# A recurrence level as 32 by 32 products at their own partitions, with two plain copies

**Profile.** One profiled execution on the slowest core, in us unless ns is written; L12 is line 12 of the kernel. 1 busy time (PEld: TensorE's weight loads), 2 busy tenths in 40 slices (PEclk: granted clock), 3 DMA queues, 4 the chain that ended last, 5 costly groups with the idle time before them and its releaser, 6 DMA issues. The chain is left out here.

```text
span 2430.1 us, 37175 instructions
## 1 busy us (share of the span) xinstructions
PE 2325.2 (96%) x14722; PEld 2194.7 (90%) x14722; DVE 1209.0 (50%) x2110; ACT 703.6 (29%) x1428; POOL 642.8 (26%) x725
## 2 busy tenths in 40 slices
PE   6989999999999999979999998989999999999997
PEld 5989999999999999868879898979899899898896
DVE  4115599999990677345543455154233233232335
ACT  5223421212212132344444323243122122121222
POOL 2443541212321777400001221242121212121213
PEclk8999999999999999999999999999999999999999
DMA  4342132323223643432216533231111111111104
GB/s 157 110 110 79 51 95 78 102 81 98 85 98 123 179 115 108 122 108 78 70 39 192 167 113 101 79 122 53 52 35 51 36 50 39 47 48 39 52 17 155
DMA packets 208951, 214.64 MB, mean 88 GB/s; under 512 B 32624, under 2 KB 190064, under 8 KB 208816
## 3 DMA queue, kind: packets, MB, share of 16 engines
q1 hardware_dynamic: 208816, 212.80, 28.1%
HBM read 153.34 MB, written 59.43 MB: 88 GB/s over the span
## 5 line engine op out<-in xcount | busy, mean ns | idle before, releaser
L250 POOL TENSOR_TENSOR w_lo<-w_raw,w_hi 128x2048 fp32r<-128x2048 f32 (+2 forms) x41 | 174.6, 4259 | 638.0 <-ACT w_hi L243 638.0
L2400 POOL TENSOR_TENSOR w_lo<-w_raw,w_hi 128x2048 fp32r<-128x2048 f32 x31 | 142.9, 4608 | 589.2 <-ACT w_hi L2424 589.2
L263 PE MATMUL ps<-f_hi,w_hi 128*128 128x384 f32 (+1 forms) x768 | 251.1, 327 | 2.4 <-POOL ff_u_lo L2396 2.4
L263 PE MATMUL ps<-f_hi,w_lo 128*128 128x384 f32 (+1 forms) x768 | 251.2, 327 | 0.0
L263 PE MATMUL ps<-f_lo,w_hi 128*128 128x384 f32 (+1 forms) x768 | 250.8, 327 | 0.0
L263 PE MATMUL ps<-h_hi,w_lo 128*128 128x384 f32 (+1 forms) x768 | 250.5, 326 | 0.0
L263 PE MATMUL ps<-h_lo,w_hi 128*128 128x384 f32 (+1 forms) x768 | 250.3, 326 | 0.0
L263 PE MATMUL ps<-h_hi,w_hi 128*128 128x384 f32 (+1 forms) x768 | 250.3, 326 | 0.0
L599 ACT ACTIVATE b_stage<-ps 128x256 f32<-128x256 f32 (+4 forms) x203 | 84.8, 418 | 534.3 <-PE ps L263 534.3
L2477 DVE TENSOR_TENSOR big<-big,ps 128x512 f32<-128x512 f32 x144 | 98.9, 687 | 272.0 <-PE ps L263 272.0
L263 PE MATMUL ps<-w_hi,h_hi 128*128 128x256 f32 (+1 forms) x792 | 225.7, 285 | 8.2 <-PEq L295 4.3
(11 more groups left out here) (226 smaller groups left out, 5467.0 us busy)
## 6 DMA issues: line engine op xcount, KB each, us to landing
w_raw<-in_w_in SPq DMA_DIRECT2D x34, 1024.0 KB, 5.7
w_raw<-in_w_up SPq DMA_DIRECT2D x16, 1024.0 KB, 5.3
w_raw<-in_w_down SPq DMA_DIRECT2D x16, 1024.0 KB, 5.1
gm_gate<-d_gate SPq DMA_DIRECT2D x48, 192.0 KB, 2.5
d_gate<-gatef_stage SPq DMA_DIRECT2D x28, 192.0 KB, 3.5
gm_y_raw<-d_y SPq DMA_DIRECT2D x8, 576.0 KB, 5.4
n_x<-in_x_prompt SPq DMA_DIRECT2D x8, 512.0 KB, 5.1
w_raw<-in_w_mem_kv SPq DMA_DIRECT2D x4, 1024.0 KB, 6.1
```

The lines of the kernel that those rows point to most:

```text
L250: engine.tensor_tensor(g.w_lo[:, s, 0:size], g.w_raw[:, s, 0:size], g.w_hi[:, s, 0:size].bitcast(F32), ALU.subtract).then_inc(g.w_split, 1)
L263: last = pe.matmul(out, left(a, kk), right(b, kk), start=(kk == 0 and n == 0), stop=(kk == k - 1 and n == 2))
L2400: G.tensor_tensor(g.w_lo[:, slot, :], g.w_raw[:, slot, :], g.w_hi[:, slot, :].bitcast(F32), ALU.subtract).then_inc(g.w_split, 1)
```

**Old kernel.**

| what | value |
|---|---|
| time, median of 3 runs | 2435.95 us (2434.66 to 2440.51) |
| profiled execution, own time | 2431.93 us |
| its span in the profile | 2430.1 us |
| mean granted TensorE clock | 0.984 of full speed |
| TensorE busy | 2325.2 us (96%) |
| VectorE busy | 1209.0 us (50%) |
| ScalarE busy | 703.6 us (29%) |
| GpSimd busy | 642.8 us (26%) |

**Reference program.**

```python
def hgrn2_chunk(state, q, k, v, log_f):
    c = q.shape[1]
    b = jnp.cumsum(log_f, axis=1)
    causal = jnp.tril(jnp.ones((c, c), dtype=bool))[None, :, :, None, None]
    decay = jnp.exp(jnp.where(causal, b[:, :, None] - b[:, None, :], -jnp.inf))
    scores = jnp.einsum('btshd,bshd->bhts', q[:, :, None] * decay, k)
    o = jnp.einsum('bhts,bshv->bthv', scores, v) + jnp.einsum('bthd,bhdv->bthv', q * jnp.exp(b), state)
    b_end = b[:, -1]
    new_state = jnp.exp(b_end)[..., None] * state + jnp.einsum(
        'bshd,bshv->bhdv', k * jnp.exp(b_end[:, None] - b), v)
    return new_state, o
```

**Patch.** At block length 32 (and still at the last level), each pair of blocks has a product of its own, 32 by 32 for each head, written to the PSUM partitions that its keys have in `smat`, all six heads in one bank. Two plain copies, one for each pair of blocks, move them to `smat`. In the sample tile, length 32 is the last level and takes the same single product and copy as before.

```diff
+def apart(i, s):
+
+    return 2 * s == rows(i) or s % 32 == 0
...
-                    lv += 1 if pos == len(levels(i)) - 1 else 2
+                    lv += 1 if apart(i, levels(i)[pos]) else 2
...
-                if 2 * s == t:
-                    level_unit(range(B_HEADS), lambda bank, j, h: pe.matmul(
-                        bank[0:s, j * s:(j + 1) * s], k[:, h, 0:s], q[:, h, s:t], start=True, stop=True))
+                if apart(i, s):
+                    def make(bank, j, h):
+                        for k0 in range(0, t, 2 * s):
+                            last = pe.matmul(bank[k0:k0 + s, j * s:(j + 1) * s], k[:, h, k0:k0 + s],
+                                             q[:, h, k0 + s:k0 + 2 * s], start=True, stop=True)
+                        return last
+                    level_unit(range(B_HEADS), make)
                     return
...
-                if 2 * s == t:
+                if apart(i, s):
                     n = lv[0]
-                    bank = level_bank()[0:s, 0:B_HEADS * s].rearrange("p (h t) -> p h t", h=B_HEADS)
+                    bank = level_bank()[:, 0:B_HEADS * s].rearrange("p (h t) -> p h t", h=B_HEADS)
                     dve.wait_ge(lv_free, n)
-                    V.tensor_copy(smat[0:s, i % 2, :, s:t], bank).then_inc(lv_free, 1)
+                    for k0 in range(0, t, 2 * s):
+                        last = V.tensor_copy(smat[k0:k0 + s, i % 2, :, k0 + s:k0 + 2 * s], bank[k0:k0 + s])
+                    last.then_inc(lv_free, 1)
                     return
```

**Estimate beforehand.** TensorE was taken to bound the recurrence. The level at 1.00 us, perhaps 0.1 more, instead of 1.26 saves 0.15 to 0.26 us a tile, 1.2 to 2.1 us over eight tiles: 2434.7 us, between 2430.5 and 2439.5.

**Effect.** The kernel needs nearly the same time, 0.3% less.

The changed kernel takes 2428.43 us, the median of 11 runs, against 2436.21 us for the kernel before (also of 11; one of those runs took 11726.05 us and hardly moves the median): a ratio of 0.997 with a 95% interval of 0.9959 to 0.9981, so 4.6 to 10 us faster. The profiled execution took 2426.67 us, with a span of 2424.9 us; that of before had 2430.1, 5.2 us more. The mean granted TensorE clock was 0.983 of full speed, against 0.984.

The account below looks back on a forecast made before the run.

Parts of the forecast that it names:

- what bounds the stage: In the recurrence, TensorE sets the pace, busy 59.99 of 60 us with filler products; VectorE's savings behind it are hidden.
- VectorE and the banks add nothing: At block length 32, shorter copies free about 0.5 us a tile off the path; one fewer PSUM bank adds nothing.
- the price of the 24 small records: At block length 32 in each large tile, 24 records hold TensorE for 1.00 us, perhaps 0.1 more, against 1.26.
- the possibility: At block length 32, products at different columns overlap fully, giving back at most 10 us; faster by over 0.3%: 0.03.
- the saving: On TensorE at block length 32: 0.15 to 0.26 us a tile, 1.2 to 2.1 us over eight tiles.
- The rival by which it would be slower: At block length 32, a record at a new column position costs 0.105 us: 10 us slower, 2446 us; chance 0.04.

**Why the prediction was wrong.**

The prediction said next to no change: 2434.7 us, with a range that began at 2430.5, and 0.93 for a time within 0.3%. Measured were 2428.43 us, 0.32% faster, below the range.

**The main cause of the gain.** TensorE sets the pace of the recurrence, and the level of block length 32 now holds it for 0.50 us in each of eight tiles, instead of 1.26 in the first and about 1.34 in the others. In the first tile half of that comes from the smaller products: with all of them written to the same PSUM partitions, 0 to 31, the level took 0.88 us. The other half comes from the products of the two block pairs writing different PSUM partitions in turn, so that they run side by side. With 96 matmul records in place of 24 the alternating order held TensorE for 1.64 us and the kernel took 2439.38, against 2.85 us and 2449.41 with the block pairs in separate runs. That the records overlap is shown by these times; the part of TensorE in which they do isn't.

**Right: what bounds the stage.** The prediction held that TensorE sets the pace, filler work included, and that each microsecond saved on it counts. TensorE is busy for 59.93 of 60 us in the middle of the stage with the change too. Of the 5.8 us that the level gave back in eight tiles, 4.7 arrived in the stage (213.5 to 208.8).

**Right but for a fraction: VectorE and the banks add nothing.** The prediction put VectorE's shorter copies off the path, and one PSUM bank less at nothing. With the plain copies alone, and the full products and two banks kept, the kernel took 2437.86 us against 2437.23, and the stage 213.2 us, 0.3 less. With the whole change they don't add, they take: the levels behind the shortened one took 0.76 us longer, and three of them waited, 0.6 us in all, for the plain copies to free a bank. That part of VectorE's work is on the path.

**Wrong: the price of the 24 small records.** The step that failed was "Twelve products are 24 records, so I estimate 1.00 us": the time that the twelve small products of a tile hold TensorE. They held it for 0.50 us. Two errors lie in the step, one of kind and one of size.

- The estimate doubled the 0.50 us that twelve such records take in the 64-row tile. These have all products at one range of partitions and so could not show the overlap between two. It was worth 0.38 us a tile. The prediction named the possibility, but left it out of the sum, and gave 0.03 to a time more than 0.3% faster.
- The 0.50 us hold about 0.12 us of getting in and out, which a longer burst pays once. Another twelve at the same partitions cost 0.38 us, so without any overlap the level would have taken 0.88 us.

The prediction put the saving at 0.15 to 0.26 us a tile, 1.2 to 2.1 us in all. It was 0.66 us in the first tile (from the filler's last start before the level to the next start behind it, 1.43 us before and 0.77 after) and 0.73 to 0.74 in the others, 5.8 us in all.

**The rival by which it would be slower**, that a record at another partition costs as much as a full one, 0.105 us, is off by more than six times: it was 0.016 alternating, and 0.032 at one range.

**What is not settled.** The stage in the trace became 4.7 us shorter and the profiled executions differ by 5.2, but the medians by 7.8 in the first series of runs and by 6.6 when the same two kernels were timed again. With 5.2 us alone, 2431.0 us would have been measured, at the low end of the range; so that the time fell below the range hangs on about 2.6 us more, which the failed step doesn't explain. Each row is a kernel against the kernel before, timed in the same series; the stage of the kernel before is read from its one trace. A minus is faster.

| what was changed | stage, us | time, us (95% interval) |
|---|---|---|
| the change, first series | -4.7 | -7.8 (-10.0 to -4.6) |
| the change, second series | -4.7 | -6.6 (-13.2 to -5.8) |
| its block pairs one after the other, second series | -3.8 | -5.8 (-11.9 to -4.9) |
| its products all at partitions 0 to 31, second series | -3.1 | -5.5 (-10.2 to -4.4) |
| only the copies, second series | -0.3 | +0.6 (-3.7 to +3.4) |
| its products four times, alternating, third series | +3.0 | +4.2 (+1.5 to +6.1) |
| its products four times, in runs, third series | +12.8 | +14.2 (+9.3 to +17.3) |

In the second series all three kernels with small products gained about 2 us more than their stage, and their intervals leave its value out. In the third the times lie 1.2 and 1.4 us on the other side of the stage, within their intervals. The clock is one candidate: in the second series the runs of the kernel before had a lower mean granted clock (0.9806 against 0.9821 with the change), and at equal clock the change was worth 5.2 us, plus or minus 1.2. But with the block pairs one after the other it was 6.4 us at equal clock, 2.6 more than the stage. For the first series the clock of most runs of the kernel before isn't known. Whether the rest is chance or comes with the small products stays open.

**What to carry to other kernels.**

When small fp32 products with a narrow stationary side can be written to different ranges of 32 PSUM partitions, alternate the ranges from one product to the next: here two ranges halved the price of a record, and the same instructions in runs of one range cost 2.85 us in place of 1.64. Do not scale the time of a burst in proportion to its records: take the fixed part from two bursts of different length, and ask whether the burst that you read the price from could have shown the overlap at all. Where TensorE is the bound, leave out the product of blocks that a mask throws away; the lighter copies alone were worth 0.3 us here. And look at what the next step waits for: once this level was short, the levels behind it took 0.76 us longer, in part because they ran into the copies that free their bank.

**What the runs showed of the hardware.**

- An fp32 record of 32 stationary and 32 moving columns (K of 128) cost 0.032 us behind one that wrote the same 32 PSUM partitions (24 took 0.88 us and 12 took 0.50), and 0.016 us when two ranges took turns (96 took 1.64 us and 24 took 0.50). At the granted clock of 1.00, which is 2.4 GHz, that is 76 and 38 cycles. Each product is two records. A full record of 128 by 128 cost 0.105 us (1.26 us for twelve). The Trainium skill, TensorEngine Tiling (Array Packing), section Instruction Overhead, states about 60 cycles of overhead for each matmul. The 38 cycles between records in the alternating burst are below that, so as a least distance between records it does not hold here; a product of two records took 76.
- A burst of small products between large ones costs some 0.12 us of its own on entering and leaving (0.50 us less twelve times 0.032), besides about 0.1 us ahead of it: the filler products start 0.17 us apart, but 0.27 us passed before the first small product (817.65 to 817.92), and the profile has the weight loads idle for 0.26 us there.
- With the block pairs one after the other the products overlap only around the change from one range to the other: 0.11 us were won there (0.88 against 0.77 us).
- One kernel's time follows the mean granted clock of its run: the kernel before took 2432.87 us at 0.984 and 2446.30 us at 0.976, on one chip. In that series the medians of three kernels lay about 2 us further from the kernel before than their stages in the trace, so a difference of 5 us is read from the stage too, and not from medians of a few runs alone.
